# Own units one unit behind the output projection, X in halves, later constants, fewer clears, and four expert steps ahead of head 1's routing

**Profile.** One profiled execution on the slowest core, in us unless ns is written; L12 is line 12 of the kernel. 1 busy time (PEld: TensorE's weight loads), 2 busy tenths in 40 slices (PEclk: granted clock), 3 DMA queues, 4 the chain that ended last, 5 costly groups with the idle time before them and its releaser, 6 DMA issues.

```text
span 1090.1 us, 17239 instructions; the slowest of 8 cores (1084.3 to 1090.1 us)
## 1 busy us (share of the span) xinstructions
PE 897.7 (82%) x7500; PEld 638.1 (59%) x7500; DVE 390.2 (36%) x647; ACT 345.4 (32%) x534; POOL 466.1 (43%) x248
## 2 busy tenths in 40 slices
PE   5999999999999989999998999955656635656555
PEld 5999999999999979887774654440001211101100
DVE  5552002114365857444352331000102166343443
ACT  6553366347366523643432221300000001000011
POOL 1798779688878736276660100000000024323320
PEclk9999999999999989999998999975555667555655
DMA  9955445565754330799999999899999999999996
GB/s 276 307 193 187 163 155 187 167 207 171 228 200 159 134 117 17 248 319 339 342 346 335 340 345 334 299 320 347 347 328 344 353 332 314 338 343 336 339 337 248
DMA packets 43018, 292.70 MB, mean 269 GB/s; under 512 B 5808, under 2 KB 6848, under 8 KB 8128
## 3 DMA queue, kind: packets, MB, share of 16 engines
q1 hardware_dynamic: 32832, 221.99, 60.2%
q0 software_dynamic: 9216, 67.11, 18.0%
q10 hardware_dynamic: 896, 2.51, 0.8%
HBM read 290.92 MB, written 0.28 MB: 267 GB/s over the span
## 4 chain that ended last, share of the span: by engine, by line
PE 56%; DMA 31%; DVE 5%; ACT 3%; POOL 2%; issue 2%; another core or an unknown queue 1%; SPq 0%; POOLq 0%; DVEq 0%; ACTq 0%
PE banks L1719 54%; DMA wown<-in_w_own 14%; DMA v_rows<-in_expert_v,expert 14%; DMA raw<-in_w_kv 3%; PE banks L1802 2%; POOL wlo L603 2%; ACT whi L697 0%; DVE spare L1706 0%; DVE lev_a L1359 0%; DVE ycv L1308 0%; ACT odn_rs L983 0%; ACT odn_rs L984 0%; DVE at__91 L1358 0%; ACT vb L957 0%
## 5 line engine op out<-in xcount | busy, mean ns | idle before, releaser
L603 POOL TENSOR_TENSOR wlo<-raw,whi 128x1024 fp32r<-128x1024 f32 x148 | 368.5, 2509 | 127.7 <-ACT whi L697 127.4
L697 ACT ACTIVATE whi<-raw 128x1024 fp32r<-128x1024 f32 x152 | 158.4, 1057 | 165.0 <-PE banks L1719 155.0
L654 POOL DMA_INDIRECT u_rows<-in_expert_u,expert x32 | 30.2, 943 | 341.4 <-DVE expert L1681 254.8
L1719 PE MATMUL banks<-xhi,whi 128*128 128x256 f32 x1088 | 151.5, 282 | 0.1
L1719 PE MATMUL banks<-xhi,wlo 128*128 128x256 f32 x1088 | 148.2, 278 | 1.2 <-POOL wlo L603 1.2
L1719 PE MATMUL banks<-xlo,whi 128*128 128x256 f32 x1088 | 147.8, 278 | 0.1
L1719 PEld LDWEIGHTS banks<-xhi,whi 128*128 128x128 f32 x1088 | 136.0, 188 | 12.5 <-issue 11.8
L1719 PEld LDWEIGHTS banks<-xhi,wlo 128*128 128x128 f32 x1088 | 135.3, 188 | 1.8 <-POOL wlo L603 1.8
L1719 PEld LDWEIGHTS banks<-xlo,whi 128*128 128x128 f32 x1088 | 135.3, 188 | 0.3 <-DVE xlo L1453 0.3
L1719 PE MATMUL banks<-v_rows,gated 128*32 128x512 f32 x256 | 56.5, 972 | 75.6 <-DMA v_rows<-in_expert_v,expert 72.5
L1706 DVE SCALAR_TENSOR_TENSOR spare<-u_rows,banks 128x1024 f32<-128x1024 f32 x64 | 78.1, 1221 | 103.3 <-DMA u_rows<-in_expert_u,expert 57.9
(11 more groups left out here) (374 smaller groups left out, 1065.5 us busy)
## 6 DMA issues: line engine op xcount, KB each, us to landing
wown<-in_w_own SPq DMA_DIRECT2D x128, 1024.0 KB, 16.8
raw<-in_w_in SPq DMA_DIRECT2D x52, 1024.0 KB, 6.0
raw<-in_w_out SPq DMA_DIRECT2D x16, 1024.0 KB, 13.3
raw<-in_w_kv SPq DMA_DIRECT2D x8, 1024.0 KB, 17.1
mem_in<-in_mem SPq DMA_DIRECT2D x4, 512.0 KB, 10.3
X<-in_x SPq DMA_DIRECT2D x1, 2048.0 KB, 23.7
dec<-rows ACTq DMA_DIRECT2D x1, 1024.0 KB, 6.4
lev_a<-rows ACTq DMA_DIRECT2D x1, 1024.0 KB, 14.0
```

The lines of the kernel that those rows point to most:

```text
L603: pool.tensor_tensor(wlo[:, at_half, :, :], raw[:, u % RING, h * HALF:(h + 1) * HALF, :], whi[:, at_half, :, :].bitcast(F32), ALU.subtract ...
L654: pool.indirect_dma_start(rows[:], None, ap[table], bass.IndirectOffsetOnAxis(ap=expert[:, t:t + 1], axis=0)).then_inc(done, 16)
L697: act.activation(whi[:, h if u0 >= U_OUT else (2 * j + h) % 4, :, :], raw[:, j, h * HALF:(h + 1) * HALF, :], ACT.Copy).then_inc(hi_ready, 1)
L1719: return nc.tensor.matmul(o, lhsT, rhs, start=start, stop=stop, **k)
```

**Starting point.**

| what | value |
|---|---|
| time, median of 3 runs | 1094.1 us (1093.61 to 1094.54) |
| time of the profiled execution | 1093.18 us |
| its span, slowest core (4) | 1090.1 us (8 cores: 1084.3 to 1090.1) |
| busy share of the span | PE 82%, PEld 59%, GpSimd 43%, VectorE 36%, ScalarE 32% |
| DMA | 292.70 MB, mean 269 GB/s |
| chain that ended last | PE 56%, DMA 31%, VectorE 5%, ScalarE 3% |

**Task.**

```python
def first_block(x, mem, ...):
    h = rmsnorm(x, ln_g)
    ...                                   # gMLP, gated delta rule, attention to mem
    x = x + mixed @ w_out                 # the output projection
    return rmsnorm(x, final_g)

def second_block(x, ...):
    h = rms_norm(x, norm_mix_gain)
    x = x + hybrid_mixer(h, ...)          # projections, two attentions, branches, out
    h = rms_norm(x, norm_ffn_gain)
    x = x + peer_ffn(h, w_query, sub_keys, expert_u, expert_v)
    return rms_norm(x, norm_final_gain)

def peer_ffn(h, w_query, sub_keys, expert_u, expert_v):
    ...                                   # top 16 experts for each token and head: idb, gb
    act = gelu(einsum('thkd,td->thk', expert_u[idb], xb))
    return einsum('thk,thkd->td', gb * act, expert_v[idb])
```

**Change tried.**

- X is loaded in two halves; the second comes after the fourth unit of memory weights, and the remaining constants come after two more units. The squares of X wait for the half that they read.
- Own columns are picked after each unit of the output projection, one tile at a time, and the own units run one unit behind (LAG 1).
- Four of the matmuls that clear a bank of the inversion's first level are left out.
- The routing of head 1 comes after expert step 3; ScalarE exponentiates head 1's gates there.
- x3 is put into the experts' bank by a matmul with the identity before step 0; the square and the last scaling read the bank, and the add on VectorE goes.

```diff
--- before.py
+++ after.py
@@ -54,6 +54,7 @@
 
 PAIR = OWN // 2
 STEPS = 2 * PAIR
+ROUTE_AFTER = 3
 
 PARTS = 3
 
@@ -498,17 +499,19 @@
             load(ap["w_kv"], U_KV, 0, 1)
             load(ap["w_kv"], U_KV, 0, 2)
             sp.dma_start(cst[:, 0:ONES + 1, :], ap["consts"][:, 0:ONES + 1, :]).then_inc(sg("ones_in"), 16)
-            sp.dma_start(X[:], ap["x"]).then_inc(ends_io, 16)
+            sp.dma_start(X[:, 0:HALF, :], ap["x"][:, 0:HALF, :]).then_inc(ends_io, 16)
             load(ap["w_kv"], U_KV, 0, 3)
+            sp.dma_start(X[:, HALF:, :], ap["x"][:, HALF:, :]).then_inc(sg("x_late"), 16)
+            load(ap["w_kv"], U_KV, 1, 0)
+            load(ap["w_kv"], U_KV, 1, 1)
             sp.dma_start(cst[:, ONES + 1:, :], ap["consts"][:, ONES + 1:, :]).then_inc(cst_in, 16)
             sp.dma_start(cw[:], ap["conv"]).then_inc(cst_in, 16)
             sp.dma_start(wab[:], ap["w_abf"]).then_inc(cst_in, 16)
             sp.dma_start(small[:, 0:1], ap["dn_g"]).then_inc(cst_in, 16)
             sp.dma_start(small[:, 1:9], ap["gmlp_ln"]).then_inc(cst_in, 16)
             sp.dma_start(small[:, 16:48], ap["head_rows"]).then_inc(cst_in, 16)
-            for i in range(1, KV_UNITS // RING):
-                for j in range(RING):
-                    load(ap["w_kv"], U_KV, i, j)
+            load(ap["w_kv"], U_KV, 1, 2)
+            load(ap["w_kv"], U_KV, 1, 3)
             stream(ap["w_in"], 28, U_IN)
 
             sp.wait_ge(sg("cross_mm"), 3)
@@ -641,7 +644,7 @@
             lower_units(U_OUT + 1, U_END)
 
             pool.wait_ge(norm_sum, N_X1 + 1)
-            pool.wait_ge(sg("own_h"), KT // 2)
+            pool.wait_ge(sg("own_h"), KT)
             pool.memset(forget_t[:], 0.0)
             pool.memset(forget_s[:], 0.0).then_inc(sg("forget_built"), 1)
             pool.wait_ge(sg("forget_dve"), 2)
@@ -808,7 +811,7 @@
                 norm_squares(N_MEM, mem_in, [(mem_ld[q], 16) for q in range(4)], mem_sq, qs)
 
             def x_squares(qs):
-                norm_squares(N_X, X, [(ends_io, 16)] * 4, T16, qs)
+                norm_squares(N_X, X, [(ends_io, 16), (ends_io, 16), (sg("x_late"), 16), (sg("x_late"), 16)], T16, qs)
 
             def upper_x(q0):
                 for q in range(q0, q0 + 2):
@@ -1064,8 +1067,8 @@
 
             def own_root(src, n, sums):
 
-                act.wait_ge(src, n)
-                act.activation(spare[:, 0:COLS], (x3, result)[n - 1][:], ACT.Square, accum_out=sumsq[:, n - 1:n]).then_inc(sg("own_sq"), 1)
+                act.wait_ge(src, (1, STEPS)[n - 1])
+                act.activation(spare[:, 0:COLS], (x3[:], expert_ps)[n - 1], ACT.Square, accum_out=sumsq[:, n - 1:n]).then_inc(sg("own_sq"), 1)
                 act.wait_ge(sg("own_sum"), n)
                 step(act.activation(root[:, n - 1:n], sums, ACT.Ln, scale=1.0 / D, bias=eps))
                 act.activation(root[:, n - 1:n], root[:, n - 1:n], ACT.Exp, scale=-0.5).then_inc(sg("own_root"), 1)
@@ -1076,12 +1079,17 @@
             for n in range(PARTS):
                 for j in range(BLOCKS):
                     act.dma_start(stacked[n * OWN:(n + 1) * OWN, j, :], parts[n][j * OWN:(j + 1) * OWN, :]).then_inc(sg("stacked"), 16)
+            def gate_weights(head):
+
+                act.wait_ge(sg("gate_arg"), head + 1)
+                act.activation(gates[:, head, :], gates[:, head, :], ACT.Exp, accum_out=gsum[:, head:head + 1]).then_inc(sg("gate_exp"), 1)
+
             for head in range(QUERY_HEADS):
                 half = slice(2 * head, 2 * head + 2)
                 act.wait_ge(sg("score_mm"), head + 1)
                 act.activation(scores[:, half].rearrange("p a n -> p (a n)"), score_ps[head][:, 0:2 * P], ACT.Copy).then_inc(sg("scores_in"), 1)
-                act.wait_ge(sg("gate_arg"), head + 1)
-                act.activation(gates[:, head, :], gates[:, head, :], ACT.Exp, accum_out=gsum[:, head:head + 1]).then_inc(sg("gate_exp"), 1)
+                if head == 0:
+                    gate_weights(0)
             act.wait_ge(sg("gated_zero"), 1)
             for t in range(STEPS):
 
@@ -1089,8 +1097,11 @@
                 step(act.activation(acts[:, t:t + 1], dots[:, 2 * t:2 * t + 1], ACT.Gelu_apprx_tanh, bias=dots[:, 2 * t + 1:2 * t + 2]))
 
                 act.activation(gated[:, t, t % PAIR::PAIR], gates_s[:, t, :], ACT.Copy, scale=acts[:, t:t + 1]).then_inc(sg("gated"), 1)
+                if t == ROUTE_AFTER:
+                    logs_and_exponentials()
+                    gate_weights(1)
             logs_and_exponentials()
-            own_root(sg("own_x"), 2, last_sum_ps)
+            own_root(sg("expert_mm"), 2, last_sum_ps)
 
 
         @block.vector
@@ -1131,17 +1142,18 @@
                     step(dve.tensor_tensor(masked, by_block, mask, ALU.mult))
                     step(dve.tensor_reduce(dst, masked.rearrange("p b t -> p t b"), AX, ALU.add))
 
-            def pick_tiles(k0):
-                tiles = slice(k0, k0 + 2)
-                pick_own(x_own[:, tiles, :], X[:, tiles, :], masked_x[:])
-                dve.tensor_tensor(h_own[:, tiles, :], x_own[:, tiles, :], gain_mix[:, tiles].unsqueeze(2).broadcast_to([P, 2, OWN]), ALU.mult
-                                  ).then_inc(sg("own_h"), 1)
+            def pick_tile(k):
+                pick_own(x_own[:, k:k + 1, :], X[:, k:k + 1, :], masked_x[:, 0:1])
+                dve.tensor_scalar(h_own[:, k, :], x_own[:, k, :], gain_mix[:, k:k + 1], None, ALU.mult).then_inc(sg("own_h"), 1)
 
             def residual_tiles(u0):
 
                 for u in range(OUT_UNITS):
                     dve.wait_ge(pe_half, 2 * (u0 + u) + 2)
                     dve.tensor_tensor(X[:, u, :], unit_ps[:, u % 2, 0:S], X[:, u, :], ALU.add).then_inc(evac[u % 2], 1)
+                    if u < OUT_UNITS - 1:
+                        dve.wait_ge(evac[u % 2], (U_OUT + u) // 2 + 1)
+                        pick_tile(u)
                     if 1 <= u <= SUMMED:
 
                         dve.wait_ge(sg("res_sq"), u)
@@ -1152,9 +1164,6 @@
                             dve.wait_ge(norm_red, 4 + u - 1)
                             dve.tensor_tensor(red[:], red[:], sq1[u - 1], ALU.add)
                             dve.tensor_tensor(red_sq2, red_sq2, sq2[u - 1], ALU.add).then_inc(norm_red, 1)
-                    if u % 2 and u < OUT_UNITS - 1:
-                        dve.wait_ge(evac[1], (U_OUT + u) // 2 + 1)
-                        pick_tiles(u - 1)
 
 
             def normed_unit(u0, u, dst, by, scale=None):
@@ -1457,7 +1466,7 @@
             step(dve.tensor_scalar(rstd[:], sums_ps[:, 0:S], EPS / D, EPS * EPS, ALU.mult, ALU.add))
             dve.scalar_tensor_tensor(rstd[:], sums_ps[:, S:2 * S], 1.0 / D, rstd[:], ALU.mult, ALU.add).then_inc(sg("mean_sq"), 1)
             dve.wait_ge(sg("res_sq"), OUT_UNITS)
-            pick_tiles(OUT_UNITS - 2)
+            pick_tile(OUT_UNITS - 1)
 
             def columns_in():
 
@@ -1693,7 +1702,8 @@
                 dve.tensor_copy(pq_tok[:, cols], query_ps[head][:, 0:COLS // QUERY_HEADS]).then_inc(sg("turn_ready"), 1)
                 dve.wait_ge(sg("turned"), T_KEYS + head)
                 dve.tensor_copy(flat(pq_t)[:, cols], turn_ps[:, cols]).then_inc(sg("turn_kept"), 1)
-                route(head)
+                if head == 0:
+                    route(0)
 
             for t in range(STEPS):
                 dve.wait_ge(u_in[t % OWN_SLOTS], 16 * (t // OWN_SLOTS + 1))
@@ -1705,12 +1715,12 @@
                     cols = slice(half * 2 * COLS, (half + 1) * 2 * COLS)
                     dve.scalar_tensor_tensor(spare[:], u_rows[t % OWN_SLOTS][:, cols], 1.0, spread_ps[n % 3].rearrange("p b n -> p (b n)"),
                                              ALU.mult, ALU.mult, accum_out=dots[:, n:n + 1]).then_inc(sg("dotted"), 1)
+                if t == ROUTE_AFTER:
+                    route(1)
 
             dve.wait_ge(sg("expert_mm"), STEPS)
-            dve.tensor_tensor(result[:], expert_ps, x3[:], ALU.add).then_inc(sg("own_x"), 1)
-            dve.wait_ge(sg("own_x"), 2)
             dve.wait_ge(sg("own_root"), 2)
-            dve.scalar_tensor_tensor(result[:], result[:], root[:, 1:2], gain_out[:], ALU.mult, ALU.mult).then_inc(sg("result"), 1)
+            dve.scalar_tensor_tensor(result[:], expert_ps, root[:, 1:2], gain_out[:], ALU.mult, ALU.mult).then_inc(sg("result"), 1)
 
 
         @block.tensor
@@ -1995,8 +2005,6 @@
                     if lev < LEVELS - 1:
                         pe.wait_ge(sg("inv_a"), lev * 4 + (g - 3))
                     pe.wait_ge(sg("inv_pt"), lev * 4 + (g - 3))
-                    if lev == 1:
-                        clear(ps[:, g, :], False)
                     for n in range(4 * g, 4 * g + 4):
                         if lev < LEVELS - 1:
                             z = diagonal_blocks(ps[:, g, :], n, lev_a, pt)
@@ -2158,8 +2166,8 @@
                 if k == 0:
                     for signal, count in own_after.get(name, ()):
                         pe.wait_ge(sg(signal), count)
```

(11 more changed lines are left out.)

**Predicted.** Limits in turn: TensorE waiting for first weights, TensorE itself, then nearly full DMA from the output projection on. Savings 1.6 + 1.0 + 0.9 + 1.2 + 0.7 = 5.4 us take 1094.1 to 1088.7 us, range 1085.5 to 1092.0.

**Outcome.** Run time went down by 0.68%.

The kernel after takes 1086.74 us, the median of 4 runs (1085.26 to 1087.87), against 1094.09 us before: ratio 0.9932, 95% interval 0.9916 to 0.9947, so it is 5.8 to 9.2 us faster. The profiled execution took 1087.87 us, and its slowest core, again core 4, spans 1086.0 us (8 cores: 1079.5 to 1086.0). In some executions the cores of one die run longer at a lower granted clock, so every ratio here compares the other executions alone, while the times beside it in the experiments are medians of all.

The account below looks back on a forecast made before the run.

Parts of the forecast that it names:

- Start: Kernel start: two TensorE idle times at the fourth memory unit (1.16 and 0.40 us) go, saving about 1.6 us.
- Clears: Inversion: four clears of 0.39 us leave TensorE's stream, partly overlapped, saving 1.0 us.
- Output projection: Output projection: the 2.90 us wait shrinks by a third; gain reaches the end only through slots freed sooner, 0.9 us.
- Experts: Expert steps: four steps ahead of head 1's routing keep the gathers supplied, where DMA was at 0.91; 1.2 us.
- End: Kernel end: the residual add of 0.69 us goes, as x3 enters the bank early; 0.7 us.
- The danger of the other side: Output projection: 15 own pairs each wait half a microsecond for weights, giving about 1097 us; chance of slower 0.05.

**Why the prediction was nearly right, and where it was not.**

The forecast was 1088.7 us, from five savings that add up to 5.4 us; the kernel took 1086.74 us, 7.35 us less than before. No single edit made it: the time fell because TensorE no longer waits for weights at the start (about 2.1 us) and because of the later edits (own units, routing, bank): gathers are fed earlier, own units end sooner and the end is shorter (2.5 us by stretches, 3.5 us by spans). The numbers by stretch are means over cores and over all profiled kernels with and without an edit.

- **Start, forecast 1.6 us from two idle times of one memory unit: 2.1 us.** The place was right, the wait only in part. The forecast said that the fourth memory unit waited behind squares of X, which waited for all of X. On all 14 cores at full clock without the edit, ScalarE ended these squares and then waited 0.3 to 1.5 us more for the unit's own weights, which stood behind all 2 MB of X in the queue. Both are in the rows of ScalarE, core 4, before and then after; with one half of X ahead of them the weights are taken up 3.3 us earlier:

```profile
29.70 2.01 ACT L757 ACTIVATE T<-X 128x1024 f32<-128x1024 f32 x2 [3.20 <-DMA X<-in_x]
32.02 2.01 ACT L697 ACTIVATE whi<-raw 128x1024 fp32r<-128x1024 f32 x2 [0.31 <-DMA raw<-in_w_kv]
```

```profile
28.76 2.01 ACT L700 ACTIVATE whi<-raw 128x1024 fp32r<-128x1024 f32 x2 [0.37 <-DMA raw<-in_w_kv]
```

  On these 14 cores the unit cost TensorE 1.4 us of waiting for its upper half (0 to 2.5 us) and 0.4 us for its lower half; in the kernel after no such wait is left. Cores at full clock begin the inversion at 387.5 us with the edit and at 389.5 us without it (2.1 us before rounding, standard error 0.4).
- **Clears, forecast 1.0 us: about 0.7 us, not clear of the scatter.** The forecast's direct effect was right: without the four clears TensorE reaches the same product 1.17 us earlier (5.40 instead of 6.57 us into the inversion). What it had at nothing is a wait behind that. On 24 of 32 cores without the clears TensorE stops at that product for 0.5 to 2.5 us, until the next block of its instructions is there (last section); with the clears 7 of 32 cores stop for so long. Counted from the first clear, where there is one, the mean inversion goes from 41.1 to 40.4 us (standard error 0.3), and the median not at all (40.6 and 40.7 us); three cores with the clears, whose granted clock fell to 0.50 for a while there, have 44.2 to 45.4 us and make up about half of the difference. Leaving out the clears alone gave 0.9994 (0.996 to 1.0028) in time, which can't tell a microsecond from nothing.
- **Output projection, forecast 0.9 us by slots freed sooner: 0.8 us, by another way.** From the end of the inversion to the forget gate's products it takes 151.7 us with the edit and 152.4 without. The own products behind the last sums wait 2.21 instead of 2.90 us, so TensorE itself gains the time. The supposed way through the DMA queue is not seen: ahead of the branches DMA dips to 0.80 as it did to 0.82, and the stretch with DMA full takes 295.1 us with the later edits and 295.3 without (four cores delayed by another 20 us there left out).
- **Experts, forecast 1.2 us: 1.0 us (standard error 0.3).** Dot products ahead of the second routing free the slots of the expert_u rows. In every kernel with both routings first, GpSimd's next gather waited 12.5 to 18.6 us for a dot product; with the new order the longest such wait is 9.4 to 11.3 us, and it comes some 17 us later. Core 4, before and then after:

```profile
901.28 0.94 POOL L654 DMA_INDIRECT u_rows<-in_expert_u,expert  x1 [14.07 <-DVE spare L1706]
```

```profile
915.74 0.94 POOL L657 DMA_INDIRECT u_rows<-in_expert_u,expert  x1 [10.60 <-DVE spare L1716]
```

  So gathers do not run dry: 16 to 30 us behind the last unit of query weights DMA moves 338 GB/s with the edit and about 308 without; over 14 us that is (338 - 308) / 338 x 14 = 1.2 us. The 32 steps take 199.5 us with it and 200.5 without; single kernels scatter by a microsecond around either.
- **End, forecast 0.7 us: 0.8 us**, 6.2 against 7.0 us from the last product to the end of the span, as the add on VectorE (0.69 us) is gone.
- **The danger of the other side**, own weights wanted a unit earlier while DMA is full: not seen. The output projection of the kernel after has 108.00 us of busy TensorE in 108 us, as before.

These add up to 2.1 + 0.7 + 0.8 + 1.0 + 0.8 = 5.4 us. That this is the forecast's sum is partly luck: the start was sized too small and the clears too large, and one term came by another way. The time fell by more, 7.35 us (5.8 to 9.2).

The spans of the cores price the edits apart. In the executions of the experiments they fall into groups, and the lowest, under 1092 us, holds in the profiled ones just the cores that were not slowed to a granted clock of 0.81 at the start. Mean spans of that group over all executions:

| kernel | cores | mean span, us | under before, us (standard error 0.7) |
|---|---|---|---|
| before | 56 | 1085.6 | |
| X in halves and later constants alone | 26 | 1083.1 | 2.5 |
| four clears left out alone | 32 | 1085.3 | 0.3 |
| later edits alone (own units, routing, bank) | 30 | 1082.1 | 3.5 |

So the start is not given back while DMA is full, the clears are worth little or nothing, and the later edits are the larger part; their neighbours ran late, which can flatter all four rows. In time, putting back the start and the clears left 4.0 us of the saving, and putting back the start alone 5.2 us (medians of the groups of executions with the lowest times), on chips where most cores were slowed at the start. There adding the start alone gave 0.998 (0.995 to 1.002) and 1.001 (0.995 to 1.006), as the slowed cores had only 0.5 us of waiting for it to take away. What stays open is why the slowest core gained 7.35 us where the stretches give 5.4: spans of before by core are on record for one execution of that chip only. The three later edits were told apart by the stretch in which each acts, and not by runs of their own.

**What to carry to other kernels.**

Where the stages of a kernel have different limits, price each edit by the idle time that it removes in its own stage, and read that idle time on all cores: the slowest core alone would have given the clears 2.7 us, where 32 cores with and 32 without them differ by 0.7. Ask also what ended last: the squares of X were in the way, but the weights behind X came later still. Work that doesn't feed the queue (the second routing) belongs behind work that frees its slots. Taking instructions from a dense TensorE stream can show just the next wait behind them, here the wait for more instructions.

**What the runs showed of the hardware.**

In the inversion TensorE can stop for 0.2 to 2.5 us with nothing in the profile's rows that it waits for, and the granted clock can fall after such a stop to 0.50, the 1.2 GHz level. Busy time by stretches around it, the kernel before, core 4 (a stop of 2.24 us), and then core 7 (none):

```profile
396.00:398.00 2.00, 0.25 (x8) 0.11 (x3) 0.06 (x1) 0.00 (x0) 0.00 (x0) 0.98 0.12 37
398.00:400.00 2.00, 1.51 (x15) 0.95 (x16) 0.69 (x1) 0.00 (x0) 0.00 (x0) 0.50 0.04 12
400.00:403.00 3.00, 3.00 (x62) 3.00 (x60) 2.06 (x3) 0.00 (x0) 0.00 (x0) 0.50 0.00 0
```

```profile
398.00:400.00 2.00, 2.00 (x76) 2.00 (x72) 1.39 (x3) 1.36 (x3) 1.31 (x2) 1.00 0.03 8
400.00:403.00 3.00, 3.00 (x110) 3.00 (x108) 2.49 (x5) 0.71 (x2) 3.00 (x3) 1.00 0.00 0
```

Core 7 has 110 products in 3 us, core 4 after its stop 62. The queues of the kernel before, core 4, from 385 to 432 us (packets, MB, share of 16 engines), with two own units of 1 MB on the first:

```profile
q1 hardware_dynamic: 1019, 2.48, 18.0%
q8 instruction: 9, 0.15, 1.3%
```

The Trainium skill, "Runtime: NRT & Kernel Launch", section "Instruction fetch mechanics", says that an engine's sequencer fetches the next page of instructions by its own DMA queue while it executes the current one, and that crossing to the next block is mostly hidden. Here it is often not hidden, and the measurement decides. The queue q8 carries 59 or 60 packets of 16 KB over a kernel of some 15,000 matmuls and weight loads, about one for 250 of them; no other engine has more than 670 instructions. On all 24 cores that stop without the clears, the stop begins at the same product, 5.40 us into the inversion; with the clears, on 11 cores with a stop of 0.3 us or more at that product, 6.57 us. It ends 2.2 to 3.0 us after the start of the last packet on q8, on each of these 35 cores. In the kernel after, core 4, TensorE resumes at 394.41 us, and q8 has one packet between 391.9 and 392.3 us, which starts at 392.07 us:

```profile
q8 instruction: 1, 0.02, 13.9%
```

The cores without the clears that don't stop had the packet they needed started by 2.2 us into the inversion, those that stop got it at 3.5 to 5.7 us. So the stops are waits for instructions, by their place and their timing; no run moved the packets to try it. With the four clears the stream is 1.17 us later at that product, which is time for the packet to land; that fits the 24 of 32 cores that stop without them and the 7 of 32 that stop for at least 0.5 us with them.

The granted clock of 0.81 in the experiments came to pairs of cores (0 and 1, 2 and 3, 4 and 5, 6 and 7), from 23 to 28 us until 184 to 189 us. With the clears alone left out cores 4 and 5 had it, while cores 6 and 7 of the same die stayed at 1.00; TensorE was busy on all four.
